# Trunk of two layers on one core: packed latent columns, a left-out masked block, x between the first modulation pieces, and the first expert's tokens by halves

## The edit

The slots `cq` (192 columns) and `kv` (160) become `la` (256) and `lb` (96): la holds cq and the first 64 columns of ckv, lb the other 64 and kr. x is loaded after 4 of the 8 w_ada pieces and transposed after the second chunk; the modulation of features 0 to 511 and of part of the rest is done by ScalarE earlier, fillers stand between, the rest of the constants is loaded later, and GpSimd's loads wait for the eighth piece (before: the sixth). Scores, transposes and the apply step of the stick-breaking (`sb`) and sliding-window (`sw`) groups leave out the block of queries 0 to 127 and keys 128 to 255. Router and rank logits lie in `lg` and are read there by VectorE. The first expert's tokens are modulated and split in two halves, and the first two half slots wait only for the first. Two fillers shrink.

```diff
-IN = {"cq": (0, 192), "kv": (192, 160), ...
+IN = {"la": (0, 256), "lb": (256, 96), ...
...
-                if n == 2 * len(FIRST_ADA):
+                if n == 4:
                     sp.dma_start(x[:], ...).then_inc(x_landed, 16)
...
-            landed(pool, 2 * len(FIRST_ADA) - 3)
+            landed(pool, 2 * len(FIRST_ADA) - 1)
...
+            ada(0, FIRST_ADA[1])
+            act.wait_ge(misc_free, use_of[("ada", 0, FIRST_ADA[1])] + 1)
+            act.wait_ge(x_turned, 1)
+            for t in range(NT):
+                first_h(t, range(4))
             act.dma_start(cst[:, C_BLK:C_END], consts[:, C_BLK:C_END]).then_inc(rest_in, 16)
-            for c in FIRST_ADA[1:]:
+            for c in FIRST_ADA[2:]:
                 ada(0, c)
             act.wait_ge(misc_free, use_of[("ada", 0, FIRST_ADA[-1])] + 1)
+            first_h(0, range(4, KC)).then_inc(h0_ready, 1)
...
-                b = take(("win", l, "cq"))
+                b = take(("win", l, "la"))
+                A(sq[:, 0:T], b[:, 0:T], ACT.Square)
+                A(sq[0:64, T:2 * T], b[0:64, T:2 * T], ACT.Square)
+                A(sq[0:64, 2 * T:3 * T], b[64:P, T:2 * T], ACT.Square)
                 A(cqT[:, 0, :], b[:, 0:T], ACT.Copy)
                 A(cqT[0:64, 1, :], b[0:64, T:2 * T], ACT.Copy)
+                A(ckT[0:64, :], b[64:P, T:2 * T], ACT.Copy).then_inc(misc_free, 1)
+                b = take(("win", l, "lb"))
+                A(sq[64:P, 2 * T:3 * T], b[0:64, 0:T], ACT.Square)
+                A(ckT[64:P, :], b[0:64, 0:T], ACT.Copy)
+                A(krT[0:32, :], b[64:96, 0:T], ACT.Copy).then_inc(misc_free, 1)
...
+                    def first_tokens():
+                        ...
+                        act.wait_ge(gat_full, 1)
+                        for k in range(4):
+                            ins = turned(k)
+                        ins.then_inc(gat_done, 1)
+                        act.wait_ge(gat_done, 1)
+                        rounded(0).then_inc(high_first, 1)
+                        act.wait_ge(last_turned, 1)
+                        rounded(1).then_inc(gat_done, 2)
...
+                    def first_tokens_low():
+                        ...
+                        dve.wait_ge(high_first, 1)
+                        rest(0).then_inc(low_first, 1)
+                        dve.wait_ge(gat_full, 2)
+                        for k in range(4, KC):
+                            ins = V.tensor_scalar(ye[:, P * k:P * k + P], lg[:, 3, P * (k - 4):P * (k - 3)],
+                                                  lnm[:, 2, 1, k:k + 1], lnm[:, 2, 0, k:k + 1], ALU.mult, ALU.add)
+                        ins.then_inc(last_turned, 1)
+                        dve.wait_ge(gat_done, 3)
+                        rest(1).then_inc(h_split, 1)
...
+            def keep_warm_first(n):
+                for _ in range(n):
+                    mm(tp[:, 1, 0:T], ones, cst[:, 0:T], start=True, stop=True)
...
+            def keys_of(g, t):
+                return P * (t + 1) if g in ("sb", "sw") else T
...
-                        ins = mm(lg[:, i, T * t:T * t + T], q[r0:r0 + rows, cq_, P * t:P * t + P],
-                                 k[r0:r0 + rows, ck_, :], start=True, stop=True)
+                        n = keys_of(g, t)
+                        ins = mm(lg[:, i, T * t:T * t + n], q[r0:r0 + rows, cq_, P * t:P * t + P],
+                                 k[r0:r0 + rows, ck_, 0:n], start=True, stop=True)
...
+                            if P * kt >= keys_of(grp, t):
+                                continue
...
-                        ins = mm(b[r0:r0 + HD, 0:T], v[:, kt, v_col(h):v_col(h) + HD],
-                                 ptS[:, u % 4, T * kt:T * kt + T], start=(kt == 0), stop=(kt == NT - 1))
+                        q0 = P * kt if grp in ("sb", "sw") else 0
+                        ins = mm(b[r0:r0 + HD, q0:T], v[:, kt, v_col(h):v_col(h) + HD],
+                                 ptS[:, u % 4, T * kt + q0:T * kt + T], start=(kt == 0), stop=(kt == NT - 1))
...
-            for c in FIRST_ADA[:-1]:
-                ada(0, c)
+            ada(0, FIRST_ADA[0])
+            keep_warm_first(5)
+            ada(0, FIRST_ADA[1])
             pe.wait_ge(x_landed, 16)
             for t in range(NT):
                 for k in range(KC):
                     ins = nc.tensor.transpose(lg[...], x[:, t, P * k:P * k + P], ident)
             ins.then_inc(x_turned, 1)
-            ada(0, FIRST_ADA[-1])
-            pe.wait_ge(rest_in, 16)
+            keep_warm_first(3)
+            ada(0, FIRST_ADA[2])
+            keep_warm_first(8)
+            ada(0, FIRST_ADA[3])
+            keep_warm_first(5)
...
-                project(l, "cq", [(True, 0, P), (True, P, 64)])
-                project(l, "kv", [(True, 0, P), (True, P, 32)])
+                project(l, "la", FEATURES)
+                project(l, "lb", [(True, 0, 96)])
...
-                    keep_warm(2)
+                    keep_warm(1)
...
                         if isinstance(i, int):
-                            keep_warm(6)
+                            keep_warm(1)
...
-                        pe.wait_ge(h_split, i + 1)
+                        if isinstance(i, int) and i == 0:
+                            pe.wait_ge(low_first, 1)
+                        else:
+                            pe.wait_ge(h_split, i + 1)
                         for h in range(HALVES):
+                            if h == 2 and isinstance(i, int) and i == 0:
+                                pe.wait_ge(h_split, 1)
```

More of the change, by code:

```diff
@@ L49 @@
 AX = mybir.AxisListType
-IN = {"cq": (0, 192), "kv": (192, 160), "swq": (352, 256), "swkv": (608, 256), "sbq": (864, 256),
+IN = {"la": (0, 256), "lb": (256, 96), "swq": (352, 256), "swkv": (608, 256), "sbq": (864, 256),
       "sbk": (1120, 256), "sbv": (1376, 256), "dfq": (1632, 256), "dfk": (1888, 256), "dfv": (2144, 256)}
@@ L152, in stream_order @@
             ada(l, *FIRST_ADA)
-        win(l, "cq", "kv", "dfq", "dfk", "dfv")
+        win(l, "la", "lb", "dfq", "dfk", "dfv")
         ada(l, *EARLY_ADA[l])
@@ L222, in misc_order @@
             xt(l, "m")
-        w(l, "cq", "kv")
+        w(l, "la", "lb")
         m(("ss", l))
@@ L247, in misc_order @@
                 ada(*a)
-        else:
-            m(("router",), ("rank",))
     return u
@@ L477, in trunk @@
         iota_in = sem("iota_in")
+        router_full = sem("router_full")
+        rank_full = sem("rank_full")
+        rank_in = sem("rank_in")
+        high_first = sem("high_first")
+        low_first = sem("low_first")
+        last_turned = sem("last_turned")
         sel_mask = sem("sel_mask")
@@ L864, in _, with first_h @@
                           allow_slow_non_contiguous=True).then_inc(pos_in, 16)
+            def first_h(t, ks):
+                for k in ks:
+                    ins = A(hT[:, k, P * t:P * t + P], lg[:, 2 * t + k // 4, P * (k % 4):P * (k % 4) + P], ACT.Identity,
+                            bias=modc[:, 0, 0, 0, k:k + 1], scale=modc[:, 0, 0, 1, k:k + 1])
+                return ins
+            ada(0, FIRST_ADA[1])
[3 more added lines that the diff above has]
+                first_h(t, range(4))
             act.dma_start(cst[:, C_BLK:C_END], consts[:, C_BLK:C_END]).then_inc(rest_in, 16)
-            for c in FIRST_ADA[1:]:
+            for c in FIRST_ADA[2:]:
                 ada(0, c)
             act.wait_ge(misc_free, use_of[("ada", 0, FIRST_ADA[-1])] + 1)
[L870 to L875, removed]
+            first_h(0, range(4, KC)).then_inc(h0_ready, 1)
             def high(i, h):
@@ L1045, in _ @@
                 else:
[L1046 to L1049, removed]
+                    act.wait_ge(rank_full, 1)
+                    act.wait_ge(sel_ready, 1)
+                    A(rank[:], lg[:, 1, 0:(NT + 1) * E].rearrange("p (a e) -> p a e", e=E), ACT.Copy).then_inc(rank_in, 1)
                     act.wait_ge(dn_inv, L + 1)
@@ L1065, in tokens_high, with turned @@
                         A(h_hi[:], ye.rearrange("p (k s) -> p k s", k=KC), ACT.Copy).then_inc(gat_done, 1)
+                    def first_tokens():
+                        def turned(k):
+                            return A(ye[:, P * k:P * k + P], lg[:, 2 + k // 4, P * (k % 4):P * (k % 4) + P], ACT.Identity,
+                                     bias=lnm[:, 2, 0, k:k + 1], scale=lnm[:, 2, 1, k:k + 1])
+                        rounded = lambda u: A(h_hi[:, 4 * u:4 * u + 4, :],
+                                              ye[:, 512 * u:512 * u + 512].rearrange("p (k s) -> p k s", k=4), ACT.Copy)
+                        act.wait_ge(gat_full, 1)
[6 more added lines that the diff above has]
+                        rounded(1).then_inc(gat_done, 2)
                     def start(i, e):
@@ L1069, in start @@
                             high(i, h)
+                        if isinstance(i, int):
+                            first_tokens()
+                            return
                         tokens(i, 0)
@@ L1232, in _ @@
```

(50 more changed lines are left out.)

## The program it belongs to

```python
h = x * (1.0 + sc_m) + sh_m                 # modulation: cond @ w_ada + b_ada, in chunks of 512 columns
proj = h @ w_in[layer]                      # columns: cq 192, ckv 128, kr 32, then swa, stick-breaking, differential
c_q -> rmsnorm(192) @ w_uq;  c_kv -> rmsnorm(128) @ w_ukv;  k_rope_raw -> rope
# sliding window:   mask = valid & (dchunk >= 0) & (dchunk < 2)   (query block 0 sees no key of block 1)
# stick-breaking:   before = pos[None, :] < pq[:, None]           (strictly causal)
# latent and differential groups: key_chunk <= query_chunk
x = layernorm(ALPHA * x + (1 + g_m) * (concat(groups) @ w_out))
h = x * (1.0 + sc_f) + sh_f
# layer 0: swiglu(h).  layer 1: top 2 of 8 experts
y = sum_e combine[:, e] * swiglu(t, w_gate[e], w_up[e], w_down[e])
x = layernorm(ALPHA * x + (1 + g_f) * y)
```

## Where the time went without the edit

| | before |
|---|---|
| median of 3 (lowest, highest) | 1418.31 us (1415.93, 1419.7) |
| the profiled execution, its span | 1413.75 us, 1411.7 us |
| mean granted clock | 0.979 |
| PE, DVE, ACT busy | 93%, 80%, 61% of the span |
| chain that ended last | PE 83%, DVE 8%, ACT 5%, DMA 2% |
| GpSimd's first parameter load issued | 22.26 us |
| its last bias load issued, and landing | 64.9 us, some 6.6 us later |
| PE busy, granted clock, 600 to 610 us | 8.62 of 10 us, 0.52 |
| first expert matmul | 619.9 us |

### Profiler output for the unedited kernel

The page is one execution under the profiler, slowest core; times in us unless marked ns, Lnnn a source line. Parts: engine busy times, 40 slices in busy tenths (PEclk is TensorE's granted clock), DMA queues, the critical chain, the costliest instruction groups (busy, mean ns, idle before and its releaser), DMA issues.

```text
span 1411.7 us, 19055 instructions
## 1 busy us (share of the span) xinstructions
PE 1317.6 (93%) x6568; PEld 1060.6 (75%) x6569; DVE 1132.2 (80%) x1337; ACT 865.2 (61%) x1227; POOL 56.0 (4%) x81
## 2 busy tenths in 40 slices
PE   2899799999998988899999999999999999999995
PEld 1678548999876874477888888888888888888773
DVE  6488769888864757449989888998898998888996
ACT  1235634444442357356787877877878778778773
POOL 3300010000000000000000000000000000000100
PEclk9999899999999999989999999999999999999998
DMA  9984449998873540439999999999999999999960
GB/s 316 345 299 178 148 123 313 323 310 326 318 252 103 191 153 13 169 110 331 362 389 389 373 386 358 379 381 366 377 375 364 384 360 375 382 366 378 387 248 33
DMA packets 208255, 414.17 MB, mean 293 GB/s; under 512 B 8824, under 2 KB 68632, under 8 KB 208192
## 3 DMA queue, kind: packets, MB, share of 16 engines
q1 hardware_dynamic: 200848, 391.93, 77.7%
q0 software_dynamic: 6336, 20.26, 4.2%
q10 hardware_dynamic: 1008, 1.13, 0.2%
HBM read 407.52 MB, written 7.88 MB: 294 GB/s over the span
## 4 chain that ended last, share of the span: by engine, by line
PE 83%; DVE 8%; ACT 5%; DMA 2%; issue 1%; SPq 1%; DVEq 0%; ACTq 0%
PE lg L2071 10%; PE lg L2073 10%; PE lg L2072 10%; PE misc L1780 7%; PE misc L2072 6%; PE misc L2071 6%; PE misc L2073 6%; PE lg L1982 3%; PE lg L1852 3%; PE lg L1851 3%; PE lg L1853 3%; DVE w_lo L1298 3%; PE misc L1785 2%; PE misc L1824 2%; DMA x<-in_x 2%; PE lg L1867 1%
## 5 line engine op out<-in xcount | busy, mean ns | idle before, releaser
L1298 DVE TENSOR_TENSOR w_lo<-ring,w_hi 128x1024 fp32r<-128x1024 f32 x528 | 616.5, 1219 | 64.6 <-ACT w_hi L881 64.4
L881 ACT ACTIVATE w_hi<-ring 128x1024 fp32r<-128x1024 f32 x528 | 526.5, 1060 | 30.8 <-PE lg L2073 17.9
L2071 PE MATMUL lg<-w_hi,h_hi 128*128 128x512 f32 (+1 forms) x768 | 292.7, 381 | 4.6 <-DVE w_lo L1298 4.6
L2073 PE MATMUL lg<-w_hi,h_lo 128*128 128x512 f32 (+1 forms) x768 | 288.3, 375 | 0.0
L2072 PE MATMUL lg<-w_lo,h_hi 128*128 128x512 f32 (+1 forms) x768 | 287.6, 375 | 0.0
L2071 PEld LDWEIGHTS lg<-w_hi,h_hi 128*128 128x128 f32 x768 | 145.0, 189 | 33.5 <-DVE w_lo L1298 4.6
L2073 PEld LDWEIGHTS lg<-w_hi,h_lo 128*128 128x128 f32 x768 | 144.7, 188 | 28.3
L2072 PEld LDWEIGHTS lg<-w_lo,h_hi 128*128 128x128 f32 x768 | 144.7, 188 | 26.3 <-issue 0.2
L2071 PE MATMUL misc<-w_hi,a_hi 128*128 128x512 f32 x352 | 141.6, 402 | 0.0
L2072 PE MATMUL misc<-w_lo,a_hi 128*128 128x512 f32 x352 | 139.5, 396 | 0.0
L2073 PE MATMUL misc<-w_hi,a_lo 128*128 128x512 f32 x352 | 138.6, 394 | 0.0
(11 more groups left out here) (351 smaller groups left out, 1661.6 us busy)
## 6 DMA issues: line engine op xcount, KB each, us to landing
ring<-in_moe_w_gate SPq DMA_DIRECT2D x88, 1024.0 KB, 6.3
ring<-in_moe_w_up SPq DMA_DIRECT2D x88, 1024.0 KB, 6.3
ring<-in_moe_w_down SPq DMA_DIRECT2D x88, 1024.0 KB, 5.5
ring<-in_w_ada SPq DMA_DIRECT2D x48, 1024.0 KB, 8.0
ring<-in_w_in SPq DMA_DIRECT2D x16, 1024.0 KB, 9.3
ring<-in_ffn_w_gate SPq DMA_DIRECT2D x11, 1024.0 KB, 6.6
ring<-in_ffn_w_up SPq DMA_DIRECT2D x11, 1024.0 KB, 6.8
ring<-in_ffn_w_down SPq DMA_DIRECT2D x11, 1024.0 KB, 5.8
```

Source lines behind the costliest of these rows:

```text
L881: A(w_hi[:, h % SPLITS, :], half_slot(ring, h), ACT.Copy).then_inc(hi_ready, 1)
L1298: V.tensor_tensor(half_slot(w_lo, h), half_slot(ring, h), w_hi[:, h % SPLITS, :].bitcast(F32), ALU.subtract).then_inc(lo_ready, 1)
L2071: mm(out_, hi, wh[:, c0:c0 + n], start=first, stop=False)
L2073: ins = mm(out_, lo, wh[:, c0:c0 + n], start=False, stop=last)
```

## Measured

The kernel now needs 1.6% less time.

The changed kernel takes 1394.53 us (median of 4, 1391.9 to 1397.01) against 1417.59 us of the kernel before (1415.93 to 1419.7, timed again beside it): ratio 0.9836, 95% interval 0.9811 to 0.9862, so 23.1 us less. The profiled executions are closer together: 1413.75 before and 1396.06 after, spans 1411.7 and 1393.9, 17.8 us apart. What the traces explain is these 17.8 us; the profiled execution of before was 3.8 us under its median and that of after 1.5 us over.

What follows compares the result with a forecast made beforehand. The prediction took TensorE to set the order nearly everywhere. Its terms 8 + 3.5 + 4 + 5.5 = 21 of 1418.3 us, less a microsecond or so for clock dips, gave 1398 us, range 1390 to 1408.

Steps and rivals of the forecast that it cites:

- That a lead won before the experts arrives whole at the end: Whole kernel: the expert stage follows TensorE's order rigidly, so what is cut ahead of the experts should arrive whole.
- Opening, about 8 us: Layer 0's opening: x in fourth place and packed columns gain TensorE about 10 us; VectorE hands on only about 8.
- the 10 us predicted: Layer 0's opening: TensorE's gain from the earlier projection start and 24 instead of 32 matmuls, about 10 us.
- not near 42: Layer 0's first projection: estimated to start near 42 us instead of 45.04, x's transposes falling between the sums.
- late biases would hand on less: Layer 0's opening: biases land near 84 us but are wanted at 76, so VectorE hands on only about 8 us.
- and not 12: Opening, GpSimd: parameter and bias loads start some 12 us later than before.
- not 84 us: Opening, GpSimd: the biases land near 84 us; their masking ran at 86.3 before.
- Layer 1's projection, 3.5 us: Layer 1's latent projection: 14.55 us becomes 24/32 of that, 3.5 us less.
- Masked block, 4 us on the chain: Scores and apply step of two attention groups: a quarter of columns and transposes goes, about 2 us a layer, 4 in all.
- about a microsecond aside for the whole kernel: Whole kernel: a microsecond or so taken off the summed gain for clock dips that shorter fillers may bring.
- Expert start, 5 to 6 us: Between router and first expert matmul: fewer fillers and a dropped 0.2 us copy save 5 to 6 us, allowing for lower clock.

## Afterwards

### Why the prediction was right, and which steps of it were not

The main cause of the 23.1 us (17.8 between the profiled executions) is that TensorE reaches the experts earlier: work that stood in its order ahead of ready or needed work was taken out or moved, in three places of about equal size. The first expert matmul started 17.5 us earlier. With the expert start's fillers put back alone the kernel took 1400.8 us, 6.3 more than the changed one; with x and the whole order of the opening put back alone 1400.5, 6.0 more; with the latent columns unpacked alone 1399.3, 4.8 more. The masked block computed again cost 2.4, within what the runs vary. The four differences add to 19.5 of 23.1; each is uncertain by some 2 to 3 us, and they need not add, as the packed columns of layer 0 are hidden behind the late biases that the new opening brings. That the sum came so near the forecast is in part luck: the masked block gave less than its 4 us, and the opening, layer 1's projection and the expert start each gave more than was forecast.

- **That a lead won before the experts arrives whole at the end: right.** 17.5 us at the first expert matmul are 17.8 at the end of the span.
- **Opening, about 8 us: right in mechanism, 9.2 at the stick-breaking softmax.** TensorE's own gain was larger than the 10 us predicted: the projection started at 38.5 us, not near 42, and ran 10.6 us against 17.4, so the up-projection came 12.8 us earlier. That late biases would hand on less also held: VectorE waited 7.07 us for the bias loads, and its first softmax came only 7.4 us earlier. The loads started 9.8 us later than before (22.3 to 32.0 us) and not 12, and landed at 80.5 and not 84 us. That this wait is what binds is shown from the other side: with the columns unpacked the up-projection came 3.3 us later and the stick-breaking softmax no later.
- **Layer 1's projection, 3.5 us: right, 3.9** (14.55 to 10.64 us). The dense stage ahead of it gave 1.4 back: from its first matmul to the next layer norm 196.4 us and not 195.0, with a granted clock of 0.83 in its first 10 us where it was 1.00. All six experiments' traces have the same 0.83, so no single part put back removes it; what brings it stays open.
- **Masked block, 4 us on the chain: the step that failed.** I took a quarter off pieces of 1.49 us timed at full clock. With the block computed again the kernel took 1397.0 us, only 2.4 more, and the stretch from the stick-breaking softmax to the output projection grew by 0.4 and 0.8 us in the two layers, not by 2 each. Two things made it less. First, a quarter of the columns is not a quarter of the time: at a granted clock of 1.00 in both kernels a pair of heads took 2.58 us without the block and 2.90 with it, 0.32 less, and its apply matmuls 1.26 and 1.48 us. Four such pairs a layer and 0.2 us of the scores before the softmax (1.10 to 0.90) make about 1.5 us a layer, an estimate from these rows. Second, the clock was lower without the block: 0.77 and 0.80 over the two stretches, against 0.81 and 0.84 with it computed again. In layer 0 this ate the gain of the stick-breaking apply step whole: from the first product to the end of the second it took 5.04 us without the block, three transposes in it taking 0.85 us, and 4.90 with it, where four took 0.60. By subtraction the lower clock took 0.5 to 0.9 us a layer, where I had set about a microsecond aside for the whole kernel. It is not the block alone: in the kernel before, the clock over the same stretches was 0.84 and 0.88, and what lowers it in the changed kernel even with the block computed stays open.
- **Expert start, 5 to 6 us: right in mechanism, 6.8** (10.7 to 17.5 us of lead), and for the reason given. Fillers account for 5.4 of it in the traces: with two and six of them back, the stretch to the first expert matmul was 63.7 us against 58.3. The other 1.4 us fit the router, by the traces alone: its matmuls began 1.16 us after the last transposes before and directly behind them now, and its logits no longer pass through a copy. The token halves hardly count while six fillers stand behind the gather; whether those fillers could have gone without the halves was not tried.

The Trainium skill, page "TensorE: Matmul & The Clock Gate", section "What's actually happening", says "the default state is throttled, and activity releases the throttle". These traces agree with it in direction: the same 16 transposes of x took 3.68 us after 8 us of idle TensorE and 1.94 us behind fillers, nearly twice as long. They do not bear out that fillers therefore pay: without any in the opening the kernel took 1393.0 us, no more than with them.

What stays open is the 5 us by which the medians differ more than the profiled pair. The kernel before ran at 1414.05 to 1422.06 us over all its timings, and only its 1413.75 execution has a trace.

### What to carry to other kernels

Ask of each filler what stands behind it in the same queue: a filler that runs past the moment its successor is ready costs its whole overhang, nearly twice as much at half clock (five took 4.61 us at a granted clock of 0.50 and 2.40 at 1.00), and these at the expert start cost 5.4 us while those of the opening bought nothing. After shortening the bounding engine's work, look for the loads that a side engine issues one after the other behind a landing: here they bound layer 0. Released two pieces earlier, they landed earlier, but the last modulation piece was summed 1.1 us later, the first projection started 3.4 us later, and the kernel took the same 1394.7 us. Price work left out by rows of the smaller shape and at the clock of its own stretch: here a quarter of the columns was 15% of the apply matmuls' time (1.48 to 1.26 us), and the stretch without it had the lower clock.

### What the runs showed of the hardware that was not expected

A granted clock of 1.00 at the start of a trace need not be a reading. From 36.5 to 40.2 us the kernel before shows 1.00, while its 16 transposes took 3.68 us; from 21.3 to 23.3 us the changed kernel shows 1.00 and did 16 in 1.94 us. The first record of the clock in the kernel before's trace lies at about 40.6 us, and in the changed kernel's at about 18.7: ahead of it the view prints 1.00 without a record. The same holds with the opening put back: the first record is at 48.1 us, and the projection that started at 45.04 took 12.1 us and not 10.6, as if its first 3 us had run at half pace (an estimate). The page "TensorE: Matmul & The Clock Gate" of the Trainium skill, section "Seeing it yourself", warns that such clock events can be unreliable; here the durations of equal records told the clock where the records had not yet begun.

GpSimd's loads for two bias tables form a long serial chain: from 32.0 us some 15 us of issuing parameter loads and clearing two tiles, then 5.4 us for a 16 KB row, 12.8 for the 2 MB table, 4.3 of issuing, then the rest of the issues and 6.2 until the last landed. Its length, from the release at 32.0 to 80.5 us, set when layer 0's first softmax could start.
